# A decoder step on eight cores: constant tables set on VectorE, another order of the first loads, a fourth early half block and a second square buffer

## The edit

- `ones_d`, `eps` and `ones_h` are set by VectorE's memsets, not loaded. ScalarE squares x 0 before it waits for `c`. `ident` is waited for only where VectorE needs it.
- ScalarE also issues the loads of `b_ada`, `norm_gain` and `valid`. SyncE's order becomes x 0, chunk, x 1, chunk, first half of the value weights, chunk, chunk, second half, x 2, the small ones, x 3, x 4.
- `EARLY` becomes 4. The modulation's parts use accumulators 3 and 4, and the fourth early block uses accumulator 3 around the last one.
- There are two square buffers. The square of a block waits for the fold two blocks before it, and the squares stand at other places in ScalarE's order. Mean square 2 stands behind block 2, not 1.
- The `lb` work of VectorE and ScalarE moves behind the norm's blocks.

```diff
--- before.py
+++ after.py
@@ -196,8 +196,12 @@
     rows_of = lambda b: SAMPLE_COLS if b == VALUES - 1 else slice(EACH * (b % 2) + P * (b // 2), EACH * (b % 2) + P * (b // 2) + P)
     count_of = lambda b: P if b < VALUES - 1 else ST
 
-    begun_after = {2 * i - 2 if i == 3 else 2 * i - 3: i for i in range(2, NH)}
-    EARLY = 3
+    begun_after = {2 * i - 2 if i < 4 else 2 * i - 3: i for i in range(2, NH)}
+
+    squares_after = {3: 4, 4: 5, 7: 6, 9: 7}
+    EARLY, PARTS_IN = 4, 3
+
+    LIMITS_AT = VALUES - 4
     W = 32
     CHUNKS = (2, 0, 3, 1)
     FC = NT // 5 // 4 * 4 + 4
@@ -214,14 +218,13 @@
         w_hi, w_lo, w_raw = t["w_hi"], t["w_lo"], t["w_raw"]
         early = Place(nc, "project_", t["w_place"], t["rest"])
         x_sb = [early(f"x{i}", [P, KD, HC]) for i in range(3)]
-        x_sq = early("x_sq", [P, KD, HC])
+        x_sq = [early("x_sq0", [P, KD, HC])]
         sb = Place(nc, "project_", t["rest"])
         w_gate = [nc.alloc_sbuf_tensor_at(f"project_w_gate{i}", [P, KD, CH], F32, offset=t["rest"] + 4 * KD * CH * i) for i in range(2)]
         v_hi, v_lo = sb("v_hi", [P, KD, CH], F32R), sb("v_lo", [P, KD, CH], F32R)
         rstd = [sb(f"rstd{i}", [P, HC]) for i in range(3)]
         x_fold = [sb(f"x_fold{i}", [P, HC]) for i in range(2)]
         parts_sb = [sb(f"parts{i}", [P, CH]) for i in range(4)]
-        out = [sb(f"out{i}", [P, FC]) for i in range(4)]
         v_out = parts_sb[0:2]
         mod = sb("mod", [P, 16, 2])
         lb, lb1, lb2, lb_s = sb("lb", [P, BH]), sb("lb1", [P, BH]), sb("lb2", [P, 2, BH]), sb("lb_s", [P, BH])
@@ -230,9 +233,11 @@
         valid_raw = [sb(f"valid_raw{i}", [P, 17]) for i in range(2)]
         b_sb, gain_sb, ones_d = sb("b_sb", [P, 24]), sb("gain_sb", [P, KD]), sb("ones_d", [P, P])
 
-        ones_raw = sb("ones_raw", [P, P])[:, :]
-        FIRST_SMALL = ((c_sb[:, :, :], "cT"), (ones_d[:, :], "ones_d"), (t["eps"][:, :], "eps"), (t["ident"][:, :], "ident"))
-        LATER_SMALL = ((b_sb[:, :], "b_ada"), (gain_sb[:, :], "norm_gain"), (ones_raw, "ones_h"), (t["gains"][:, :], "qk_gain"), (lb2[:, :, :], "lb"))
+        ones_raw = sb("ones_raw", [P, P])
+        x_sq.append(nc.alloc_sbuf_tensor_at("project_x_sq1", [P, KD, HC], F32, offset=sb.at))
+        out = [sb(f"out{i}", [P, FC]) for i in range(4)]
+        MOD_SMALL = ((b_sb[:, :], "b_ada"), (gain_sb[:, :], "norm_gain"))
+        LATER_SMALL = ((t["gains"][:, :], "qk_gain"), (lb2[:, :, :], "lb"))
         before_h = [nc.alloc_sbuf_tensor_at(f"project_before_h{i}", [P, KD, NT], F32, offset=t["h_place"] + 4 * KD * NT * i) for i in range(2)]
         w_ada = [before_h[c // 2][:, :, EACH * (c % 2) + HC:][:, :, 0:CH] for c in range(4)]
         v_raw_half = [before_h[i][:, :, HC + CH:HC + CH + CH // 2] for i in range(2)]
@@ -243,7 +248,7 @@
         ada_ps = [ps(f"ada_ps{i}", [P, 24, 2], F32) for i in range(2)]
         gate_ps, ss_ps = ada_ps[1][:, 16:24, :], ps("ss_ps", [P, CH], F32)
 
-        first_small, later_small = sem("first_small_loaded"), sem("later_small_loaded")
+        c_in, ident_in, mod_small, later_small = sem("c_loaded"), sem("ident_loaded"), sem("mod_small_loaded"), sem("later_small_loaded")
         ada_in = [sem(f"w_ada{c}_loaded") for c in range(4)]
         v_raw_in = [sem(f"v_raw{j}_loaded") for j in range(2)]
         gate_in = [sem(f"w_gate{i}_loaded") for i in range(2)]
@@ -252,7 +257,7 @@
         v_stored = [sem(f"v_out{i}_stored") for i in range(2)]
         w_raw_in = t["w_raw_in"] = [sem(f"w_raw{i}_loaded") for i in range(W_SLOTS)]
         stored = t["parts_stored"]
-        names = ("steps zeroed select_set c_exp_done silu_done lb_diff_done lb_exp_done part_done part_copied ada_done mod_done gate_mm_done sq_done folding fold_done ss_done log_done rstd_done "
+        names = ("consts_set steps zeroed select_set c_exp_done silu_done lb_diff_done lb_exp_done part_done part_copied ada_done mod_done gate_mm_done sq_done folding fold_done ss_done log_done rstd_done "
                  "t_done hi_done lo_done v_hi_done v_lo_done unit_done v_copied w_hi_done w_lo_done sig_done dve_out_done valid_set")
         s = {n: sem(n) for n in names.split()}
         t["w_hi_done"], t["w_lo_done"] = s["w_hi_done"], s["w_lo_done"]
@@ -322,22 +327,20 @@
         def sync_program(sp):
             load_x(sp, 0)
             load_ada(sp, 0)
+            load_x(sp, 1)
+            load_ada(sp, 1)
             load_values(sp, 0)
-            load_ada(sp, 1)
+            load_ada(sp, 2)
+            load_ada(sp, 3)
+            load_values(sp, 1)
+            load_x(sp, 2)
             for dst, src in LATER_SMALL:
                 sp.dma_start(dst, dr[src]).then_inc(later_small, 16)
-            load_x(sp, 1)
-            for e in range(2):
-                for f in range(2):
-                    sp.dma_start(valid_raw[e][P // 2 * f:P // 2 * (f + 1), :], dr["valid"][e::2]).then_inc(valid_in, 16)
-            load_ada(sp, 2)
-            load_values(sp, 1)
-            load_ada(sp, 3)
-            for i in range(2, 5):
+            for i in range(3, 5):
                 load_x(sp, i)
             for b in range(VALUES):
-                if b - 1 in begun_after and begun_after[b - 1] + 3 < NH:
-                    load_x(sp, begun_after[b - 1] + 3)
+                if b - 2 in begun_after and begun_after[b - 2] + 3 < NH:
+                    load_x(sp, begun_after[b - 2] + 3)
                 if VALUES - 4 <= b < VALUES - 1:
                     load_tile(sp, b - VALUES + 4)
                 store_values(sp, b)
@@ -378,7 +381,7 @@
         def ada_part(pe, nth):
             pe.wait_ge(ada_in[CHUNKS[nth]], 16)
             wait(pe, s["part_copied"], nth - 1)
-            part(pe, acc[EARLY + nth % 2], w_ada[CHUNKS[nth]])
+            part(pe, acc[PARTS_IN + nth % 2], w_ada[CHUNKS[nth]])
 
         def ada(pe, nth):
             add_parts(pe, ada_ps[CHUNKS[nth] % 2], 4 * CHUNKS[nth], nth, parts_sb[nth]).then_inc(s["ada_done"], 1)
@@ -423,22 +426,24 @@
             mm.then_inc(s["unit_done"], 1)
 
         def tensor_program(pe):
-            pe.wait_ge(first_small, 16 * len(FIRST_SMALL))
+            pe.wait_ge(s["consts_set"], 6)
             mean_square(pe, 0)
             pe.wait_ge(s["silu_done"], 1)
             ada_part(pe, 0)
             pe.wait_ge(s["select_set"], 1)
             ada(pe, 0)
+            mean_square(pe, 1)
             ada_part(pe, 1)
             ada(pe, 1)
             values(pe, 0, range(4))
-            mean_square(pe, 1)
+            values(pe, 1, range(4))
             ada_part(pe, 2)
-            values(pe, 1, range(4))
+            values(pe, 2, range(4))
             ada(pe, 2)
-            values(pe, 2, range(4))
             ada_part(pe, 3)
+            values(pe, 3, range(2))
             ada(pe, 3)
+            values(pe, 3, range(2, 4))
             for b in range(VALUES):
                 values(pe, b, range(4, KD) if b < EARLY else range(KD))
                 if b in begun_after:
@@ -455,8 +460,8 @@
 
         def square(act, i):
             act.wait_ge(x_in[i % 3], 16 * (i // 3 + 1))
-            wait(act, s["fold_done"], i)
-            act.activation(x_sq[:, :, :], x_sb[i % 3][:, :, :], ACT.Square).then_inc(s["sq_done"], 1)
+            wait(act, s["fold_done"], i - 1)
+            act.activation(x_sq[i % 2][:, :, :], x_sb[i % 3][:, :, :], ACT.Square).then_inc(s["sq_done"], 1)
 
         def root(act, i):
             act.wait_ge(s["ss_done"], i + 1)
@@ -477,7 +482,7 @@
 
         def copy_part(act, nth):
             act.wait_ge(s["part_done"], nth + 1)
-            bank, sums = (acc[EARLY + nth % 2], parts_sb[nth]) if nth < 4 else (ss_ps, parts_sb[nth - 2])
+            bank, sums = (acc[PARTS_IN + nth % 2], parts_sb[nth]) if nth < 4 else (ss_ps, parts_sb[nth - 2])
             act.copy(sums[:, :], bank[:, :]).then_inc(s["part_copied"], 1)
 
         def values_high(act, k):
@@ -509,42 +514,51 @@
             act.activation(to, bank, ACT.Sigmoid).then_inc(s["sig_done"], 1)
 
         def scalar_program(act):
-            for dst, src in FIRST_SMALL:
-                act.dma_start(dst, dr[src]).then_inc(first_small, 16)
+            act.dma_start(c_sb[:, :, :], dr["cT"]).then_inc(c_in, 16)
+            act.dma_start(t["ident"][:, :], dr["ident"]).then_inc(ident_in, 16)
+            for dst, src in MOD_SMALL:
+                act.dma_start(dst, dr[src]).then_inc(mod_small, 16)
+            for e in range(2):
+                for f in range(2):
+                    act.dma_start(valid_raw[e][P // 2 * f:P // 2 * (f + 1), :], dr["valid"][e::2]).then_inc(valid_in, 16)
             act.preload_act_table_set("natural_log_exp_and_others")
-            act.wait_ge(first_small, 16 * len(FIRST_SMALL))
+            square(act, 0)
+            act.wait_ge(c_in, 16)
             act.wait_ge(s["zeroed"], 1)
             act.activation(c_act[:, :, 0:2], c_sb[:, :, :], ACT.Exp, scale=-1.0).then_inc(s["c_exp_done"], 1)
-            square(act, 0)
```

(88 more changed lines are left out.)

## What the kernel has to compute

```python
def rmsnorm(x, gain):
    xf = x.astype(jnp.float32)
    y = xf * lax.rsqrt(jnp.mean(xf * xf, axis=-1, keepdims=True) + EPS) * gain.astype(jnp.float32)
    return y.astype(x.dtype)

def mixer_layer(x, c, kv_bufs, hgrn_state, lb, norm_gain, w_ada, b_ada, w_in, q_gain, k_gain, o_gain, w_ba, w_bb, w_o):
    shift, scale, gate = jnp.split(jax.nn.silu(c) @ w_ada + b_ada, 3, axis=-1)
    h = rmsnorm(x, norm_gain) * (1 + scale[:, None]) + shift[:, None]
    qa, ka, va, za, qb, fb, ib, zb, ga, gb = jnp.split(h @ w_in, cuts, axis=-1)
    ...
```

## The kernel as it stood

| what | value |
|---|---|
| measured time, median of 3 | 792.09 us (789.83 to 794.4) |
| the profiled execution's own time | 786.76 us |
| its span on the slowest core | 785.0 us |
| TensorE busy | 711.5 us, 91% of the span |
| VectorE, ScalarE, GpSimd busy | 361.7, 368.0, 165.0 us |
| TensorE busy, 0 to 60 us | 27.8 us |
| TensorE busy, 60 to 120 us | 51.7 us |
| TensorE busy, 120 to 240 us | 120.0 us |
| granted clock, 60 to 70 us | 0.83 |

### Its profile

One profiled execution on the slowest core, in us unless ns is written; L12 is line 12 of the kernel. 1 busy time (PEld: TensorE's weight loads), 2 busy tenths in 40 slices (PEclk: granted clock), 3 DMA queues, 4 the chain that ended last, 5 costly groups with the idle time before them and its releaser, 6 DMA issues. The chain is left out here.

```text
span 785.0 us, 16060 instructions; the slowest of 8 cores (775.5 to 785.0 us)
## 1 busy us (share of the span) xinstructions
PE 711.5 (91%) x6483; PEld 638.6 (81%) x6483; DVE 361.7 (46%) x810; ACT 368.0 (47%) x738; POOL 165.0 (21%) x129
## 2 busy tenths in 40 slices
PE   0677889999999989998999997999999989899698
PEld 0246778789899989998888897998988979778697
DVE  0258468201111134437776722554464554555673
ACT  1335656321211455644554434676666666554550
POOL 0213472121101651333433310000000000100332
PEclk9999999999999989999999998999999999999899
DMA  7874351364205665662432336447666456586951
GB/s 218 249 242 136 94 149 53 134 206 167 71 33 167 191 201 178 200 189 74 143 87 75 87 86 181 113 115 239 184 179 194 137 175 196 183 248 222 269 200 56
DMA packets 102481, 124.00 MB, mean 158 GB/s; under 512 B 27000, under 2 KB 76472, under 8 KB 102152
## 3 DMA queue, kind: packets, MB, share of 16 engines
q1 hardware_dynamic: 101832, 122.84, 51.7%
q10 hardware_dynamic: 576, 0.14, 0.1%
HBM read 98.47 MB, written 24.48 MB: 157 GB/s over the span
## 5 line engine op out<-in xcount | busy, mean ns | idle before, releaser
L1664 PE MATMUL attention_u<-h_hi,w_hi 128*128 128x264 f32 (+3 forms) x416 | 130.4, 314 | 5.0 <-PEq L149 2.7
L1665 PE MATMUL attention_u<-h_lo,w_hi 128*128 128x264 f32 (+3 forms) x416 | 124.6, 300 | 0.0
L1666 PE MATMUL attention_u<-h_hi,w_lo 128*128 128x264 f32 (+3 forms) x416 | 124.4, 299 | 0.0
L855 PE MATMUL hgrn_u<-h_hi,w_hi 128*128 128x344 f32 (+3 forms) x288 | 96.1, 334 | 0.0
L1664 PEld LDWEIGHTS attention_u<-h_hi,w_hi 128*128 128x128 f32 x416 | 79.3, 191 | 19.1 <-issue 16.2
L856 PE MATMUL hgrn_u<-h_lo,w_hi 128*128 128x344 f32 (+3 forms) x288 | 87.9, 305 | 0.0
L857 PE MATMUL hgrn_u<-h_hi,w_lo 128*128 128x344 f32 (+3 forms) x288 | 87.8, 305 | 0.0
L1665 PEld LDWEIGHTS attention_u<-h_lo,w_hi 128*128 128x128 f32 x416 | 79.5, 191 | 0.0
L1666 PEld LDWEIGHTS attention_u<-h_hi,w_lo 128*128 128x128 f32 x416 | 79.4, 191 | 0.0
L420 PE MATMUL project_acc<-h_hi,w_hi 128*128 128x416 f32 (+2 forms) x224 | 74.5, 333 | 0.0
L422 PE MATMUL project_acc<-h_hi,w_lo 128*128 128x416 f32 (+2 forms) x224 | 74.3, 332 | 0.0
(11 more groups left out here) (272 smaller groups left out, 1529.4 us busy)
## 6 DMA issues: line engine op xcount, KB each, us to landing
w_raw<-in_w_qkv SPq DMA_DIRECT2D x36, 512.0 KB, 4.8
project_x<-in_xT SPq DMA_DIRECT2D x8, 1032.0 KB, 8.4
project_before_h<-in_w_ada SPq DMA_DIRECT2D x4, 2048.0 KB, 19.9
w_raw<-in_w_g SPq DMA_DIRECT2D x16, 512.0 KB, 4.9
w_raw<-in_w_b SPq DMA_DIRECT2D x12, 512.0 KB, 5.0
scratch_i_rows<-project_parts SPq DMA_DIRECT2D x16, 256.0 KB, 2.5
project_w_gate<-in_w_ada SPq DMA_DIRECT2D x2, 2048.0 KB, 13.4
hgrn_past_v<-scratch_i_rows SPq DMA_DIRECT2D x16, 256.0 KB, 3.4
```

Of the source, the lines that this page charges most:

```text
L855: pe.matmul(to, w_hi[b][:, k, :], h_hi[:, k, c], start=(k == 0), stop=False)
L1664: pe.matmul(to, w_hi[b][:, k, :], h_hi[:, k, c], start=(k == 0), stop=False)
L1665: pe.matmul(to, w_hi[b][:, k, :], h_lo[:, k, c], start=False, stop=False)
L1666: mm = pe.matmul(to, w_lo[b][:, k, :], h_hi[:, k, c], start=False, stop=(k == KD - 1))
```

## A guess before measuring

TensorE works without a break from about 110 us, so only idle or slow time in the projection's front could be gained: 1.0 + 2.0 + 0.7 = 3.7 us at most, 3.3 taken, 792.1 to 788.8 us, range 784.5 to 792.6.

## Measured

The kernel now needs 1.2% more time.

The changed kernel takes 801.75 us (median of 4 runs, 801.45 to 801.92), the kernel before 793.25 us beside it (789.83 to 796.18). The ratio is 1.0119, with a 95% interval from 1.0089 to 1.0149: 1.2% slower, where 0.4% faster was forecast.

What follows compares the result with a forecast made beforehand.

Steps and rivals of the forecast that it cites:

- The root of x 2 behind block 2: Before block 4: x 2 squared about 5 us later, its fold holding mean square 2; the root's place was not priced.
- the wait before block 4: On TensorE: the fold of x 2 would hold mean square 2 and block 4 for 2 to 3 us, against 1.26 before.
- The first product: First value product at the projection's start: about 41.6 us instead of 43.5, 1.9 us earlier.
- the fold of x 1: At the start: the modulation's second part still stands behind this fold, its chain as long as before.
- The second half of the channels: Values' second half, waiting for modulation parts 2 and 3 behind a fourth block: starts at 63.6 us instead of 63.2.
- The fourth half block: Early value work on TensorE: 12 products, 2.7 us of work done in otherwise idle time.
- The later gaps: TensorE idle after block 4: 2.02 us at 108.66 should go, a third of 2.29 us at 95.24 counted as gained.
- the mean square of x 5: Gap of 2.02 us before the mean square at 108.66: should go, as two square buffers let square 5 begin earlier.
- the wait before block 6: Gap of 2.29 us at 95.24: same chain as before, a third counted as gained, 0.7 us.
- The rival to the other side: Late square 2 and VectorE's second-half sequence cost 5 us, not 2.5; x 5's fold still collides: 793.5 us; slower given 0.11.
- the lowest chance, 0.11: Whole kernel: chance of slower; 0.42 went to faster by over 0.5%, 0.47 to within.

## Review

### Why the prediction was wrong

The main cause of the 9.4 us is that two orders of work were changed, each of which makes TensorE wait, and neither is paid back by what the change removes. One is the place of the root of x 2: on ScalarE it now stands behind the copy of block 2, which waits for a store, and behind square 3. The other is the order of the start: x 1 is loaded ahead of the second chunk of the modulation weights, and its mean square stands ahead of that chunk's product. With both orders put back, and tables on VectorE, the fourth half block and the two square buffers kept, the kernel took 789.67 us beside 794.24 (ratio 0.9922); with the change it took 801.75 beside 793.25 (1.0119). The first put back alone gave 6.3 us, the second alone 3.9 us, both together 15.6 us. They gain more together than apart: an earlier start runs into the late root, and an earlier root runs into the fold of x 2, which is late from the start (4.52 us of idle time with the start left as it is).

**The root of x 2 behind block 2: the step that failed most.** The prediction saw that square 2 and its fold come later and priced the wait before block 4 at 2 to 3 us. It followed GpSimd's fold and TensorE's mean square, and stopped there. That part was not far off: against the start of the second half of the channels square 2 came 3.9 us later, where 5 was said. In the trace the mean square ran at 79.07 us and waited 0.29 us only; the root followed at 85.25, where before the change it had followed within 1.5 us. On ScalarE's program the root now stood behind the copy of block 2 and behind square 3. The copy needs the buffer of block 0, whose store SyncE had issued behind two x loads (6.11 us of waiting); square 3 takes 1.91 us; and its fold on GpSimd stretched VectorE's scaling of x 2 from 3.27 to 6.06 us. The result was 10.15 us of idle TensorE before block 4 on the slowest core, 8.6 to 10.5 over the cores. With mean square and root put back behind block 1 the gap was gone on all cores, though the store of block 0 took as long, and the kernel took 0.8% less (ratio to before 1.0039 in place of 1.0119); with square 3 alone moved behind the high parts, 0.5% less (1.0067). The kernel before showed the pattern in small: there the copy of block 4 stood ahead of the root of x 3 and waited 2.12 us for a store, and TensorE then stood idle for 2.29 us before block 6.

**The first product: wrong in sign.** The prediction had it at 41.6 us, 1.9 us earlier. It came at 45.84 us on the slowest core, and 5.6 us later by the median of the cores (45.4 against 39.8). The first mean square did come earlier, 21.09 us against 23.10 on one and the same core, by the tables and the early square; nothing of it reached the products. The prediction took the second modulation chunk as there when wanted, since before TensorE was the one to be late. But it was late by little: TensorE took the chunk up 1.5 us or less after it had landed, and on two cores it already waited for it (0.18 and 1.11 us), so an earlier mean square could gain no more than that. In the changed order the chunk landed at 32.8 us instead of 29.0 (medians). With mean square 1 moved out of its way TensorE waited 6.60 us for that load on the slowest core, and the first product came only 0.6 us earlier. So the load comes first, and the fold of x 1, which the prediction named, adds about a microsecond. What is left of the 5.6 us, under a microsecond, was not followed.

**The second half of the channels.** It was put at 63.6 us, 0.4 us late, and began at 68.61 on the slowest core (medians 67.4 against 60.5). Most of this is the late start carried on.

**The fourth half block: right as a count, the agreement of the stretch partly luck.** It was priced at 2.7 us, and 12 products at 0.23 us each, at the full clock, are 2.8 us. In the kernel with both orders put back, and the small loads (`b_ada`, `norm_gain`, `valid` and two more) back on SyncE, 14.8 us pass from the start of the second half to block 4, where 17.6 passed before, again 2.8 us. But two other terms cancel in it: TensorE waited 2.8 us for the fold of x 2 where it had waited 0.6, and it was granted the full clock where it had been granted 0.86 (medians of the cores). On the three cores that were granted 0.81 to 0.90 the stretch took 16.2 to 17.5 us.

**The later gaps: near in their sum, not in the parts.** The prediction counted 2.0 us for the mean square of x 5 and 0.7 us, a third, for the wait before block 6. From block 4 to the last value product it took 76.9 us with the change and 76.2 in that last kernel, against 78.9 before: 2.0 and 2.7 us. Both gaps went in full with the change, 4.3 us on the slowest core and 3.1 by the median of the cores. The 2.0 us before the mean square of x 5 were there on the slowest core alone; the other seven had about 0.5, and 2.0 to 2.9 before block 6. Some 1.2 us went back into the clock, granted at 0.954 over this stretch where it was 0.979 before.

**The clock** was no term of the sum. In the gap it fell, to a granted 0.69 from 82 to 92 us on the slowest core, and products after it took up to 0.79 us where they take 0.39 at the full 2.4 GHz. Behind block 4, to the last value product, the granted clock was 0.954 with the change, 0.934 with the start put back alone (10 to 13 us of idle time before block 4), 0.972 with the root put back alone and 0.983 with both (medians of the cores). So the gap seems to cost some more behind it, but no run isolates this.

**The rival to the other side** had the right place, the late square 2 and VectorE's second half, with 5 us for it and 793.5 us as its end. That lay outside the stated range, which ended at 792.6. The wait for the store and square 3 ahead of the root were in neither case, and the lowest chance, 0.11, was given to what happened.

What stays open: why the second chunk lands 3.8 us later with x 1 ahead of it than with the value weights, which are as large. With the start's order of before it landed at 29.6 us (median), so the order is what does it, but not by which mechanism. One thing in the traces may bear on it: in the changed kernel, up to 28 us, the pieces of x, of 1,032 bytes, took 69 to 92 ns each on the mean of a core, and the value weights' pieces of 1,024 bytes 48 to 54, though the medians are 47 and 46. Moving the x loads behind the store of block 0 was not tried, so the store's share of the gap is read from the timeline only. How large the excess of 15.6 us over 6.3 and 3.9 is stays open: by the medians 13 us stand against 5 and 3, in the traces 12.0 against 5.2 and 3.1.

### What to carry to other kernels

When a step moves on one engine, follow its result through the program of every engine that touches it, and list what now stands ahead of it there; a wait that belongs to another buffer (here a store's) becomes a wait of the chain. A store issued behind large loads can take as long as they do (here 6.2 to 8.0 us in place of about 2), so nothing on the critical chain should stand behind a copy that needs its buffer. Put prices on loads by when they land in the new order, not by who was late in the old one. And read a gap on all cores before it is priced: the slowest core can be the only one that has it.

### What the runs showed of the hardware

Issuing a load earlier did not always land it earlier. With the change, which issues x 1 at 2.2 us, it landed at 27.5 us, where it landed at 32.4 before (medians of the cores). But with the small loads on ScalarE, SyncE issued x 1 at 16.8 to 19.5 us (both orders put back), and it landed at 33.6 to 43.6 us; with them on SyncE it was issued at 21 to 25 us and landed at 31.6 to 34.8 us. In the first case the next two loads of 2 and 1 MB are issued at 20 to 28 us, before x 1 has landed, in the second at 29 to 32. This fits loads in flight together delaying each other; no run moved the loads behind x 1 alone. The Trainium skill's page "DMA: Bandwidth & Descriptors", section "Queues, rings and completion order", says that completion is not first in, first out per issuing engine, as a transfer is split over up to 16 rings and its data carry no barrier. The landings here agree: with the small loads on SyncE, `b_ada`, issued at 16.9 us, landed at 27.5 on one core, before the 2 MB chunk that was issued at 8.4 and landed at 30.1. The split itself no run here shows. In these kernels the small loads had acted as a pause between large ones: without it the first product came at 43.6 us, with it at 41.4.

The store of block 0, of 256 KB, took 6.2 to 8.0 us from issue to landing with the change, issued 1.4 us behind the second of two 1 MB loads; on the slowest core it landed at 82.8 us, and that load at 82.2. A later store with no load ahead of it, issued at 93.5 us on the same core, took 2.0 us.
